# One token tile of four takes its chosen rows by indexed fetches in the product-key layer

## What was changed

Tile 3 of layer 0 (the second 128 tokens of `ctx`) leaves both stages of products, which are left with 384 tokens. It is searched first. Its 128 expert numbers per token become indices; GpSimd issues 256 indexed fetches, each of one row of 1024 numbers per token: 128 of `u`, then 128 of `v`. VectorE multiplies each fetched `u` row with the token's own row and sums it (80 in the first stage, 48 in the second). ScalarE weighs each `v` row, and GpSimd adds it to the sum. The step of the search is 3.9 in place of 4.2 in layer 0. In both layers the spread of the gate over rows moves from the query projection to keys 8 to 15 of the second stage.

```diff
-STEP = {2: 2.0, 4: 4.2}
+STEP = {2: 2.0, 3: 3.9}
+    APART = {"both0": 3}
+    FIRST_FETCHES = 80
+    FETCHES = [(table, s) for table in "uv" for s in range(HT)]
+    GATES_AT = 8
...
+        b.ALL = len(PEERS[name][1]) * SEQ
+        b.skip = 0 if b.apart is None else 1
+        b.T = b.ALL - b.skip * P
+        b.search = [b.apart] * b.skip + list(range(b.NTT))
+        b.fetch_first = [b.apart_sum] + [queries[t] for t in b.search[0:2]]
+        b.fetch_then = [queries[t] for t in b.search] + [b.keys..., flat_score[:, 0:D]]
...
+    def fetched_in_second(i):
+        return min(len(FETCHES), FIRST_FETCHES + -(-(len(FETCHES) - FIRST_FETCHES) * (i + 1) // (PEER_K - 4)))
... VectorE
+            def tile_apart(t):
+                then().scalar_tensor_tensor(out=b.dots, in0=b.chosen[:, 0, :], scalar=float(PEER_K), in1=b.chosen[:, 1, :],
+                                            op0=ALU.mult, op1=ALU.add)
+                then().tensor_copy(b.index, b.dots)
+                then().tensor_copy(b.apart_w, b.best.rearrange("p h k -> p (h k)"))
...
+            def take_fetched(n):
+                if table == "v" and s % PEER_TOP == 0:
+                    then().tensor_tensor(b.dots[:, g], b.dots[:, g], b.apart_w[:, g], ALU.mult)
+                if table == "u":
+                    vector.wait_ge(*after("fetched", name, n))
+                    vector.tensor_tensor_reduce(rows, rows, b.apart_rows, 1.0, 0.0, ALU.mult, ALU.add, w)
...
-            while now[0] < PEER_K or cost is not None:
+            while now[0] < PEER_K or cost is not None or ready is not None and taken < FIRST_FETCHES:
+                if ready is not None and taken < FIRST_FETCHES * (now[0] + 1 - ready) / (PEER_K - ready) ...:
+                    take_fetched(taken)
+                    spent += 1.3
                 while cost is not None and spent < STEP[b.NTT]:
... second stage, VectorE
+                gates_beside(i, name, l, streams)
+                while b.skip and taken < fetched_in_second(i):
+                    take_fetched(taken)
... second stage, ScalarE
+            def weigh_row(n):
+                scalar.wait_ge(*after("fetched", name, n))
+                scalar.wait_ge(*after("row weights", name, s // PEER_TOP))
+                scalar.activation(rows, rows, ACT.Copy, scale=b.dots[:, s:s + 1])
...
                 if i + 1 < PEER_K:
                     round_part(i + 1)
+                while b.skip and weighed < fetched_in_second(i):
+                    weigh_row(weighed)
... GpSimd
+            def fetch(n):
+                if old is not None:
+                    gpsimd.wait_ge(*after("taken", name, old))
+                gpsimd.indirect_dma_start(place, None, tables[table][:, :],
+                                          bass.IndirectOffsetOnAxis(ap=b.index[:, s:s + 1], axis=0))
+            def add_row(n):
+                gpsimd.wait_ge(*after("row weighed", name, n))
+                gpsimd.tensor_tensor(b.apart_sum, b.apart_sum, rows, ALU.add)
```

More of the change, by code:

```diff
@@ L558, in peer_buffers @@
         b, room = Stage(), Room(GATES, ARENA)
-        b.T = len(PEERS[name][1]) * SEQ
+        b.ALL = len(PEERS[name][1]) * SEQ
+        b.apart = APART.get(name)
+        b.skip = 0 if b.apart is None else 1
+        b.T = b.ALL - b.skip * P
         b.NTT, b.PER_TILE = b.T // P, P // TB
+        b.search = [b.apart] * b.skip + list(range(b.NTT))
         b.BATCHES = b.T // TB
+        b.both_cols = at(all_cols, slice(None), slice(None), slice(0, b.ALL))
         b.cols = at(all_cols, slice(None), slice(None), slice(0, b.T))
+        b.gate_rows = [arena[:, room.top + i * D:room.top + (i + 1) * D] for i in range(len(PEERS[name][1]))]
         b.act = [room([AT_ONCE, b.T]) for _ in range(3)]
-        kept = room.top
+        b.index, b.apart_w, b.dots = room([HT], U32), room([HT]), room([HT])
+        b.q, b.keys = room([b.ALL // P, PEER_H, P]), room([PEER_H, PEER_K])
+        b.score = room([NS, PEER_K])
+        kept = room.top - D
         b.slots16 = [room([4, P], F16) for _ in range(2)]
@@ L591, in peer_buffers @@
         b.PARTS = 4 * SEQ // b.T
+        b.apart_rows, b.apart_sum = (arena[:, i * D:(i + 1) * D] for i in range(2))
+        queries = [b.q[:, t].rearrange("p h n -> p (h n)") for t in range(b.ALL // P)]
+        b.fetch_first = [b.apart_sum] + [queries[t] for t in b.search[0:2]]
+        b.fetch_then = [queries[t] for t in b.search] + [b.keys.rearrange("p h k -> p (h k)"), flat_score[:, 0:D]]
         b.parts = [tuple(rounded[:, j * b.T:(j + 1) * b.T] for j in (2 * i, 2 * i + 1)) for i in range(b.PARTS)]
+        b.gate_diag = arena[:, room.top:room.top + D].rearrange("p (k m) -> p k m", k=KD)
         b.gated = [room([BANK]) for _ in range(2)]
@@ L598, in _build, with fetched @@
     pe = {name: peer_buffers(name) for name in PEERS}
+    def fetched(b, n):
+        m, ring = (n, b.fetch_first) if n < FIRST_FETCHES else (n - FIRST_FETCHES, b.fetch_then)
+        old = n - len(ring) if m >= len(ring) else None
+        if m == 0 and n:
+            old = n - 1
+        return ring[m % len(ring)], old
+    def fetched_in_second(i):
+        return min(len(FETCHES), FIRST_FETCHES + -(-(len(FETCHES) - FIRST_FETCHES) * (i + 1) // (PEER_K - 4)))
     def weight_of_key(b, i):
@@ L1173, in peer @@
                     claim(o, "pq", name, j, i)
-                    said = product3(psum[o][:, 0:b.T], [(chunk_parts(section, j, k, slice(i * P, (i + 1) * P)),
-                                                         at(b.cols, slice(None), k)) for k in range(KD)])
+                    said = product3(psum[o][:, 0:b.ALL], [(chunk_parts(section, j, k, slice(i * P, (i + 1) * P)),
+                                                           at(b.both_cols, slice(None), k)) for k in range(KD)])
                     said.then_inc(*T.mark(("filled", "pq", name, j, i), *(chunk_done(section, j) if i else ())))
-                if j == 0:
-                    for i, (stream, _, _) in enumerate(PEERS[name][1]):
-                        spread_gate(b.gate_diag[i], i, name, "p", stream)
+            for h in range(2 * b.skip):
+                claim(6 + h, "apart rows", name, h)
+                for k in range(4 * h, 4 * h + 4):
+                    said = product(psum[6 + h][:, (k - 4 * h) * P:(k - 4 * h + 1) * P],
+                                   [(c[:, k, b.T:b.ALL].bitcast(F32), ident[:]) for c in b.both_cols])
+                said.then_inc(*T.mark(("filled", "apart rows", name, h)))
             tensor.wait_ge(*after("loaded", f"keys {name}"))
@@ L1191, in scores @@
                         said = tensor.matmul(psum[4 + c][:, (h - h0) * P:(h - h0 + 1) * P],
-                                             b.q[half:half + DH, h, t * P:(t + 1) * P], b.keys[half:half + DH, h, :],
+                                             b.q[half:half + DH, b.search[t], h, :], b.keys[half:half + DH, h, :],
                                              start=True, stop=True)
@@ L1222, in peer @@
             scores(0, 0)
-            half_scored, slotted, scored, built = 0, 0, 1, 0
+            half_scored, slotted, scored, built = 0, b.skip, 1, 0
             i = 0
@@ L1227, in peer @@
                     hidden(i)
-                if slotted < b.NTT and step_of(name, "chosen", slotted) + 1 <= i:
+                if slotted < len(b.search) and step_of(name, "chosen", slotted) + 1 <= i:
                     slots(slotted)
                     slotted += 1
-                if half_scored < b.NTT and step_of(name, "scored", half_scored, 0) + 1 <= i:
+                if half_scored < scored and step_of(name, "scored", half_scored, 0) + 1 <= i:
                     scores(half_scored, 1)
                     half_scored += 1
-                if scored < b.NTT and step_of(name, "slotted", scored - 1) + 1 <= i:
+                free = step_of(name, "slotted", scored - 1) if scored > b.skip else step_of(name, "scored", 0, 1)
+                if half_scored == scored < len(b.search) and free + 1 <= i:
                     scores(scored, 0)
@@ L1245, in peer @@
             for i in range(PEER_K):
+                for n, (stream, _, _) in enumerate(PEERS[name][1]):
+                    if i == GATES_AT + 4 * n + 1:
+                        spread_gate(b.gate_diag, 0, name, "p", stream)
                 tile = ("v", name, i)
@@ L1770, in keep_gate, with gates_beside @@
                 copy_out(gate_rows[i][:, h * 512:(h + 1) * 512], psum[2 * i + h][:, :], "gate", *tag, h)
+        def gates_beside(i, name, l, streams):
+            b = pe[name]
+            for n, (stream, _, number) in enumerate(streams):
+                if i == GATES_AT + 4 * n:
+                    gate_diagonal(b.gate_diag, l, number, 5 * KD, name, "p", stream)
+                if i == GATES_AT + 4 * n + 2:
+                    for p in range(PEER_K // AT_ONCE - 3, PEER_K // AT_ONCE):
+                        vector.wait_ge(*after("stored", "act", name, p))
+                    for h in range(2):
```

(133 more changed lines are left out.)

12 lines of the change are left out of this document (5 added, 7 removed).

## The program it belongs to

```python
def peer(h, w_pq, sub_keys, u_tab, v_tab):
    q = (h @ w_pq).reshape(B, T, PEER_HEADS, 2, PEER_HALF)
    s = jnp.einsum('bthcd,hckd->bthck', q, sub_keys)
    top_s, top_i = lax.top_k(s, PEER_TOPK)                       # 16 of 128, twice
    cand = top_s[..., 0, :, None] + top_s[..., 1, None, :]
    best_s, best_j = lax.top_k(cand.reshape(..., 256), PEER_TOPK)
    expert = i1 * PEER_KEYS + i2                                 # from top_i and best_j
    w = jax.nn.softmax(best_s, axis=-1)
    # for 128 tokens at a time, 128 experts each, D = 1024
    u = jnp.take(u_tab, ec, axis=0)
    act = jax.nn.gelu(jnp.einsum('cd,ced->ce', hc, u), approximate=False)
    v = jnp.take(v_tab, ec, axis=0)
    return jnp.einsum('ce,ced->cd', (act * wc).astype(h.dtype), v)
```

## The kernel as it stood

| | us |
|---|---|
| median of 3 runs | 4489.02 (4486.47 to 4490.73) |
| the profiled execution | 4491.06, span 4489.7 |
| PE busy | 4074.0 (91%) |
| PEld busy | 3279.3 (73%) |
| DVE busy | 2725.2 (61%) |
| ACT busy | 1759.3 (39%) |
| POOL busy | 248.4 (6%) |

### Profiler output for the unedited kernel

The page is one execution under the profiler, slowest core; times in us unless marked ns, Lnnn a source line. Parts: engine busy times, 40 slices in busy tenths (PEclk is TensorE's granted clock), DMA queues, the critical chain, the costliest instruction groups (busy, mean ns, idle before and its releaser), DMA issues.

```text
span 4489.7 us, 55654 instructions
## 1 busy us (share of the span) xinstructions
PE 4074.0 (91%) x21188; PEld 3279.3 (73%) x21188; DVE 2725.2 (61%) x4440; ACT 1759.3 (39%) x2521; POOL 248.4 (6%) x326
## 2 busy tenths in 40 slices
PE   7799989887999696799999999999996789999998
PEld 4567756456877554688888888888885689998776
DVE  3456862235588675488788624444446669975665
ACT  2235741123467222234444522222222334664443
POOL 0000000000000080000000000000000400110000
PEclk9799999767999888899999999999998889999999
DMA  5356975323589201144554656656652046788885
GB/s 182 115 177 241 324 264 166 94 75 114 187 314 334 74 8 33 54 152 162 196 174 170 220 195 190 197 186 201 192 162 65 8 158 211 237 278 272 272 267 178
DMA packets 362569, 796.42 MB, mean 177 GB/s; under 512 B 28960, under 2 KB 185168, under 8 KB 355904
## 3 DMA queue, kind: packets, MB, share of 16 engines
q1 hardware_dynamic: 335808, 681.43, 46.8%
q0 software_dynamic: 23328, 107.36, 6.2%
q10 hardware_dynamic: 3168, 4.07, 0.3%
HBM read 691.05 MB, written 101.71 MB: 177 GB/s over the span
## 4 chain that ended last, share of the span: by engine, by line
PE 74%; DVE 15%; DMA 5%; ACT 3%; issue 2%; ACTq 0%; DVEq 0%; SPq 0%; POOLq 0%
PE bank L635 63%; DVE split_lo L1306 5%; PE bank L732 4%; DMA weight<-in_moe_gate_up 4%; PE bank L1108 2%; ACT split_hi L2200 2%; PE bank L686 2%; PE bank L695 1%; DVE arena L1798 1%; ACT arena L2255 1%; DVE x_cols_lo L1800 0%; PE bank L1191 0%; DMA weight<-in_moe_w_down 0%; DVE small L1336 0%; DVE arena L1329 0%
## 5 line engine op out<-in xcount | busy, mean ns | idle before, releaser
L1306 DVE TENSOR_TENSOR split_lo<-weight,split_hi 128x1024 fp32r<-128x1024 f32 x1002 | 1209.6, 1219 | 903.3 <-ACT split_hi L2200 899.1
L2200 ACT ACTIVATE split_hi<-weight 128x1024 fp32r<-128x1024 f32 x1002 | 1048.8, 1054 | 1078.2 <-PE bank L635 918.8
L635 PE MATMUL bank<-split_hi,rounded 128*128 128x512 f32 x3712 | 1176.5, 393 | 9.6 <-DVE rounded L2130 5.3
L635 PE MATMUL bank<-x_cols_hi,split_hi 128*128 128x256 f32 (+1 forms) x2400 | 818.8, 341 | 34.2 <-DVE split_lo L1306 34.2
L635 PEld LDWEIGHTS bank<-split_hi,rounded 128*128 128x128 f32 x3712 | 697.5, 188 | 191.8 <-DVE rounded L2130 42.9
L635 PE MATMUL bank<-x_cols_lo,split_hi 128*128 128x256 f32 (+1 forms) x2400 | 808.5, 337 | 0.0
L635 PE MATMUL bank<-x_cols_hi,split_lo 128*128 128x256 f32 (+1 forms) x2400 | 807.9, 337 | 0.0
L635 PE MATMUL bank<-split_lo,rounded 128*128 128x512 f32 x1856 | 723.8, 390 | 0.0
L635 PEld LDWEIGHTS bank<-x_cols_hi,split_hi 128*128 128x128 f32 x2400 | 462.7, 193 | 80.4 <-issue 36.0
L635 PE MATMUL bank<-split_hi,x_cols_hi 128*128 128x512 f32 (+4 forms) x1296 | 455.9, 352 | 68.7 <-DVE split_lo L1306 63.7
L635 PEld LDWEIGHTS bank<-x_cols_hi,split_lo 128*128 128x128 f32 x2400 | 461.7, 192 | 46.1
(11 more groups left out here) (325 smaller groups left out, 3397.3 us busy)
## 6 DMA issues: line engine op xcount, KB each, us to landing
weight<-in_moe_gate_up SPq DMA_DIRECT2D x256, 512.0 KB, 4.9
weight<-in_peer_u_t SPq DMA_DIRECT2D x256, 512.0 KB, 3.7
weight<-in_peer_v SPq DMA_DIRECT2D x256, 512.0 KB, 3.6
weight<-in_moe_w_down SPq DMA_DIRECT2D x128, 512.0 KB, 5.1
weight<-in_w_mod SPq DMA_DIRECT2D x96, 512.0 KB, 4.5
act_both<-arena POOLq DMA_DIRECT2D x64, 512.0 KB, 3.2
weights_both<-arena POOLq DMA_DIRECT2D x32, 1024.0 KB, 4.5
arena<-weights_both SPq DMA_DIRECT2D x16, 2048.0 KB, 12.3
```

Source lines behind the costliest of these rows:

```text
L635: said = tensor.matmul(o, lhsT, rhs, start=(first and i == 0), stop=(last and i == len(pairs) - 1))
L1306: vector.tensor_tensor(lo, w, hi.bitcast(F32), ALU.subtract).then_inc(*V.mark(("split", tile)))
L2200: scalar.activation(parts_of(tile)[0], shaped(weight_of(tile), tiles[i][1]), ACT.Copy).then_inc(*S.mark(("split_hi", tile)))
```

## Forecast, written ahead of the run

The prediction took VectorE's work to bound layer 0's first stage and the data its second. From 4489 us it took off 130 and 60 us to reach about 4300 us, range 4215 to 4405.

## On the chip

The kernel now needs 3.2% less time.

The kernel after the change takes 4342.99 us (4337.29 to 4352.09, 4 runs) against 4487.75 us before in the same runs: a ratio of 0.9682, 95% interval 0.9658 to 0.9706, or 145 us less. 4300 us were forecast, inside a range of 4215 to 4405. The sum was two terms: 130 us from the first stage of layer 0 and 60 us from the second.

What follows compares the result with a forecast made beforehand.

Steps and rivals of the forecast that it cites:

- First stage: Layer 0's first stage: VectorE's work goes from 551 to about 600 us, above TensorE's 586; stage 630 us, 130 less.
- Second stage: Layer 0's second stage: the data bound it at 640 us, 60 us less than its 700.
- The bound by data: Second stage: 202 MB need 658 us at some 307 GB/s, somewhat less if a full share carries more; taken as 640.
- GpSimd's work as an average over the stage: Second stage: GpSimd's additions and fetch issues need at least 397 us, about 550 us if an indexed issue takes 1.5 us.
- The strongest way to a slower end: Second stage: fetches cost GpSimd 3+ us, ScalarE's copies wait: 128 x 5.6 + 48 x 4.7 = 940 us; kernel 4600.

## Looking back

### Why the prediction was right in its direction and its range, and wrong in the second stage

The main cause of the outcome: TensorE's work in both stages of layer 0 (products with `u` in the first, with `v` in the second) fell by a quarter, and the first stage gave 136.5 us back. In the second stage, GpSimd's additions of the fetched `v` rows ate nearly all of the gain: it went from 697.8 to 690.3 us. With these additions cut from 1024 to 16 columns and all else kept, it took 561.5 us and the kernel 4211.73 us, 131 us less than the changed kernel's 4342.99.

First stage (forecast: VectorE's work becomes about 600 us, more than TensorE's 586, the stage takes 630 us, 130 less). The size is right to 6 us and VectorE's work came nearly as forecast: in the trace after, it is busy 587 of 625 us, and the 80 row products took 1.22 us each, as read from another operation of the same width. TensorE is busy 594 of 625 us, no less than VectorE, so that VectorE paces this stage isn't shown.

Second stage (forecast: bound by the data at 307 GB/s, 640 us, 60 less). This is the step that failed, in three ways.

- The bound by data. The rate at a full share of the DMA engines had been scaled up from a stretch of the kernel before with a share of 0.60. The stage runs at 361 GB/s at its start, where the share is full and a key (one tile of 128 rows of `v` with its 18 products) takes 4.8 us. With additions of 16 columns it then runs at 388 GB/s, a key in 4.2 us. So this limit is at most the 561.5 us of that run, not 640. The two errors, too high here and too low in what follows, partly cancel in the total, and that is luck: with 561 us in the place of 640, the forecast's own sum would have given some 4220 us (an estimate), 120 us below the measured time.
- GpSimd's work as an average over the stage. The forecast had 550 us of it in 640, and saw room (its own terms add up to 566). But 48 of the 176 fetches of this stage are `u` rows, which GpSimd doesn't add, so all additions fall into the last 92 keys or so. There 1.42 rows a key at 4.0 us (2.44 addition, 1.23 issue, the rest handshakes) are 5.7 us a key against TensorE's 4.1. The terms were near: 2.36 us forecast for an addition, 1.5 us for an indexed issue. That this is enough by itself was shown twice. With VectorE's low parts cut to 128 of 1024 columns, GpSimd was full at 3.8 us a row and the kernel still took 4301.77 us. With writes in place of the additions, VectorE was at its normal lengths, GpSimd full at 4.3 us a row, and the kernel took 4369.68 us.
- VectorE's standing still, which the forecast had not at all. While GpSimd adds, VectorE's operations with two inputs in SBUF wait for the end of the addition. So a key costs VectorE 2.31 us of work and some 1.42 x 2.44 us of standing still, 5.8 us by this estimate and 5.7 us in the trace. In the changed kernel, from 2720 to 3080 us, 78% of the chain of work that ended last (each piece followed back to what released it) is in these operations. With the `v` fetches left out, GpSimd idle a third of the time and the data's rate down from 299 to 166 GB/s, only 20 us were won. The Trainium skill has this on the page "SBUF — State Buffer", section "Who interferes with whom": a VectorE instruction with two SBUF inputs contends with a GpSimd instruction that reads SBUF, not with one that only writes it. The traces agree with it: the low part of a tile took 2.26 us on average beside additions and 1.23 us beside writes.

The two limits, 5.8 and 5.7 us a key by these estimates, lie within some 2% of each other. VectorE holds the changed kernel, and GpSimd stands right behind it. Less work for VectorE alone gave 41 us, no `v` fetches alone 20 us, both together 108 us. About 130 us were won only in the two runs where the additions were cut to 16 columns or made by VectorE. A sign of the standing still was in the trace before: around 1610 us, where GpSimd was at scalings and additions of 512 columns, one two-input operation of VectorE took 1.12 and 1.60 us, and 0.68 us at the median of its 32 instructions. The longer one began beside an addition and ended 0.55 us after it:

```profile
1610.02 1.12 DVE L1887 TENSOR_TENSOR arena<-ident,arena 128x512 f32<-128x512 f32 x1
1617.79 1.60 DVE L1887 TENSOR_TENSOR arena<-ident,arena 128x512 f32<-128x512 f32 x1
1617.75 1.09 POOL L2622 TENSOR_TENSOR arena<-arena 128x512 f32<-128x512 f32 x1
```

The strongest way to a slower end (an indexed fetch at 3 us or more of GpSimd, 4600 us) did not come: the issue takes 0.98 us at the median of `v` rows and 1.23 us on average. Its 5.6 and 4.7 us a row come from no row of a trace; a row took 4.0 us. Its mechanism, ScalarE waiting in its order for fetched rows, wasn't what held the changed kernel: there ScalarE waited 1.0 us for such rows from 2720 to 3210 us. It came where VectorE's work was cut (116 of 360 us) and with the writes (148 of 360 us).

What stays open is how far the order of waits adds to the two limits: in the kernel without `v` fetches a key took 5.5 us and neither engine was full, GpSimd waiting 109 of 360 us for ScalarE's weighing. Larger rings for the fetched rows, or additions spread from the stage's beginning, were not tried.

### What to carry to other kernels

Work given to an idle engine is costed where it falls, not as an average over the stage, and its engine's issues and handshakes are added to it: 2.44 us of addition was 4.0 us a row. Before two-input work goes to GpSimd, count the two-input work that VectorE has beside it: here the sum of a row cost VectorE 2.44 us of standing still when GpSimd made it, and 1.29 us when VectorE made it itself in one operation with the weighing, and the kernel was 129 us faster that way, as good as without the additions. When lifting one suspected limit gives little, lift two together before dropping either.

### What the runs showed of the hardware

- GpSimd's addition of 128x1024 fp32 took 2.40 to 2.66 us on average in the runs that kept it, a write of the same size 0.96 us. Beside the first, VectorE's two-input operations of 1.21 us took up to 4.0 us; beside the second, 1.23 us.
- GpSimd's issue of an indexed fetch of 128 rows of 4 KB took 0.93 us at the least. On average it took 1.05 us where VectorE was 37% busy, 0.99 us at 52% and 1.35 us at 92%. Whether VectorE's work lengthens it is not shown.
- Data flowed at 388 GB/s over 230 us with weight tiles, read-back and indexed fetches together, while TensorE was 99% busy. An indexed fetch of `v` rows landed 5.8 us after its issue at the median, from 2720 to 3080 us of the changed kernel.
